# Gate and up products of a feed-forward layer: two matmuls of 256 columns joined into one of 512

### What is the reference?

```python
def swiglu(x, w_gate, w_up, w_down):
    return (jax.nn.silu(x @ w_gate) * (x @ w_up)) @ w_down

for l in range(DEPTH):
    h = h + 0.5 * swiglu(rms_norm(h, ffn1_norm[l]), ffn1_w_gate[l], ffn1_w_up[l], ffn1_w_down[l])
    h = h + hybrid_mixer(...)
    h = h + 0.5 * swiglu(rms_norm(h, ffn2_norm[l]), ffn2_w_gate[l], ffn2_w_up[l], ffn2_w_down[l])
```

### What was edited?

The transposed x is laid out so that the upper half and the remainder of one chunk adjoin. One matmul of 512 columns multiplies the upper weights by both; its two halves land in the two halves of one bank. The remainder of the weights by the upper half of x, 256 columns, adds into the first half of that bank. A bank now holds one column half f of gate or up, so a group fills all four banks of W. VectorE adds the two halves of each bank with a reduction into `gate_sum` and `up_sum` in SBUF; silu and the hidden product read these, 256 columns at a time, where they read banks of 512 before. TensorE runs f = 0 of gate and up, then f = 1, and the first half of the next group waits for the sums of the first half of this one. `used` of a gate chunk is counted after its second half. In the tail of a stage the calls are in the same order as in `group`. The diff, cut to its core:

```diff
-        xT_hi = at("xT_hi", [P, KC, SEQ], F32R)
-        xT_lo = at("xT_lo", [P, KC, SEQ], F32R)
+        xT_both = at("xT_both", [P, KC, 2, SEQ], F32R)
+        xT_hi, xT_lo = xT_both[:, :, 0], xT_both[:, :, 1]
 ...
-        sg = at("sg", [P, 2, 512])
-        hb = at("hb", [P, 512])
+        gate_sum = at("gate_sum", [P, 2, SEQ])
+        up_sum = at("up_sum", [P, 2, SEQ])
+        sg = at("sg", [P, 2, SEQ])
+        hb = at("hb", [P, 2, SEQ])
         hT_hi = at("hT_hi", [P, 2, 2, SEQ], F32R)
         hT_lo = at("hT_lo", [P, 2, 2, SEQ], F32R)
 ...
-            def ffn(c0, last):
-                def silu(parity, consumed):
-
-                    act.wait_ge(used, consumed.v)
-                    s.activation(sg[:, parity, :], W[:, 2 * parity, :], ACT.Silu).then_inc(ff["sg"], 1)
-
+            def ffn(c0, g0, last):
+                def silu(f, n):
+
+                    act.wait_ge(ff["gate"], (n + (f + 1)).v)
+                    s.activation(sg[:, f, :], gate_sum[:, f, :], ACT.Silu).then_inc(ff["sg"], 1)
+
 ...
-            def ffn(c0, sg0, last):
-
-                def hidden(parity, consumed, n):
-
-                    dve.wait_ge(used, consumed.v)
-                    dve.wait_ge(ff["sg"], n.v)
-                    v.tensor_tensor(hb[:], W[:, 2 * parity + 1, :], sg[:, parity, :], ALU.mult)
+            def ffn(c0, g0, last):
+
+                def gate_sums(f, sm, n):
+
+                    dve.wait_ge(sm, n.v)
+                    v.tensor_reduce(gate_sum[:, f, :], W[:, 2 * f, :].rearrange("p (h t) -> p t h", h=2), AX, ALU.add).then_inc(ff["gate"], 1)
+
+                def up_sums(f, sm, n):
+                    dve.wait_ge(sm, n.v)
+                    v.tensor_reduce(up_sum[:, f, :], W[:, 2 * f + 1, :].rearrange("p (h t) -> p t h", h=2), AX, ALU.add)
                     v.drain().then_inc(ff["h"], 1)
-                    hi, lo = (t[:, parity].rearrange("p a t -> p (a t)") for t in (hT_hi, hT_lo))
-                    v.tensor_copy(hi, hb[:])
+
+                def hidden(parity, f, n):
+                    dve.wait_ge(ff["sg"], (n + (f + 1)).v)
+                    v.tensor_tensor(hb[:, f, :], up_sum[:, f, :], sg[:, f, :], ALU.mult)
                     v.drain()
-                    v.tensor_tensor(lo, hb[:], hi.bitcast(F32), ALU.subtract)
+                    hi, lo = hT_hi[:, parity, f, :], hT_lo[:, parity, f, :]
+                    v.tensor_copy(hi, hb[:, f, :])
+                    v.drain()
+                    v.tensor_tensor(lo, hb[:, f, :], hi.bitcast(F32), ALU.subtract)
                     v.drain().then_inc(ff["hT"], 1)
 
-                rest(c0 + 3)
+                def group(parity, n, c, freed=None):
+
+                    gate_sums(0, ff["first"], n + 1)
+                    up_sums(0, ff["first"], n + 2)
+                    hidden(parity, 0, n)
+                    gate_sums(1, used, c + 1)
+                    if freed is not None:
+                        rest(freed)
+                    up_sums(1, used, c + 2)
+                    hidden(parity, 1, n)
+
+                group(0, g0, c0, c0 + 3)
                 rest(c0 + 4)
-                hidden(0, c0 + 2, sg0 + 1)
                 with dve.Fori(0, (FF_GROUPS - 3) // 2) as i:
                     for t in range(2):
                         c = (c0 + (2 + 3 * t)).plus(i, 6)
-                        rest(c + 3)
+                        group(1 - t, (g0 + 2 * (t + 1)).plus(i, 4), c, c + 3)
                         rest(c + 4)
-                        hidden(1 - t, c + 2, (sg0 + (t + 2)).plus(i, 2))
                         rest(c + 5)
 ...
             def ffn(c0, h0, call, norm_count, midway=None):
 
-                def up(c, bank, first=False):
-                    pe.wait_ge(lo_ready, (c + 1).v)
+                def columns(c, f, bank, first=False):
+
                     hi, lo = w_hi[split_slot(c)], w_lo[split_slot(c)]
-                    for f in range(2):
-                        for kc in range(KC):
-                            if first and f == 0:
-                                wait_block(call, 0, kc)
-                            cols = slice(kc * FF_COLS + f * P, kc * FF_COLS + (f + 1) * P)
-                            last = exact_w(W[:, bank, f * SEQ:(f + 1) * SEQ], hi[:, cols], lo[:, cols], kc)
-                    last.then_inc(used, 1)
-
-                def exact_w(out, hi, lo, kc):
-                    t.matmul(out, hi, xT_hi[:, kc, :], start=(kc == 0), stop=False)
-                    t.matmul(out, hi, xT_lo[:, kc, :], start=False, stop=False)
-                    return t.matmul(out, lo, xT_hi[:, kc, :], start=False, stop=(kc == KC - 1))
+                    for kc in range(KC):
+                        if first:
+                            wait_block(call, 0, kc)
+                        cols = slice(kc * FF_COLS + f * P, kc * FF_COLS + (f + 1) * P)
+                        wide, narrow = W[:, bank, :], W[:, bank, 0:SEQ]
+                        if kc < KC - 1:
+                            t.matmul(wide, hi[:, cols], xT_both[:, kc].rearrange("p h t -> p (h t)"), start=(kc == 0), stop=False)
+                            t.matmul(narrow, lo[:, cols], xT_hi[:, kc, :], start=False, stop=False)
+                        else:
+                            t.matmul(narrow, lo[:, cols], xT_hi[:, kc, :], start=False, stop=False)
+                            last = t.matmul(wide, hi[:, cols], xT_both[:, kc].rearrange("p h t -> p (h t)"), start=False, stop=True)
+                    return last
+
+                def up(c, n, first=False):
+
+                    for f, i in ((0, 0), (1, 0), (0, 1), (1, 1)) if first else ((0, 0), (0, 1), (1, 0), (1, 1)):
+                        if i == 0 and not first:
+                            pe.wait_ge(ff["h"], (n + (f + 1 - 2)).v)
+                        if f == 0:
+                            pe.wait_ge(lo_ready, (c + (i + 1)).v)
+                        columns(c + i, f, 2 * f + i, first and f == 0 and i == 0).then_inc(used if f else ff["first"], 1)
 
 ...
-                up(c0, 0, True)
-                up(c0 + 1, 1)
-                first = True
+                up(c0, h0, True)
+
                 def group(c, j_par, n, first):
 
-                    pe.wait_ge(ff["h"], n.v)
-                    up(c, 2 * (1 - j_par))
-                    up(c + 1, 2 * (1 - j_par) + 1)
+                    up(c, n)
                     down(c + 2, j_par, n, first, False)
-                group(c0 + 2, 0, h0 + 1, True)
-                group(c0 + 5, 1, h0 + 2, False)
+                group(c0 + 2, 0, h0 + 2, True)
+                group(c0 + 5, 1, h0 + 4, False)
                 with pe.Fori(0, (FF_GROUPS - 3) // 2) as i:
                     for p in range(2):
-                        group((c0 + (8 + 3 * p)).plus(i, 6), p, (h0 + (3 + p)).plus(i, 2), False)
-                down(c0 + (FF_CHUNKS - 1), 0, h0 + FF_GROUPS, False, True, midway)
+                        group((c0 + (8 + 3 * p)).plus(i, 6), p, (h0 + 2 * (3 + p)).plus(i, 4), False)
+                down(c0 + (FF_CHUNKS - 1), 0, h0 + 2 * FF_GROUPS, False, True, midway)
 
```

More of the change, by code:

```diff
@@ L348, in build_program @@
         od = {n: sem("od_" + n) for n in ("pad", "tp", "tr", "xc", "hi", "lo", "gates", "ri", "nla", "exp", "m2", "sqrt", "h", "out_hi", "done", "sp", "sp2")}
-        rt = {n: sem("rt_" + n) for n in ("logitsT", "logits_sb", "logits", "max", "exp", "chosen", "ranks", "counts", "ready")}
+        rt = {n: sem("rt_" + n) for n in ("logitsT", "logits_sb", "logits", "max", "exp", "chosen", "ranks", "ready")}
         me = {n: sem("me_" + n) for n in ("xp", "pick", "ga", "xe", "pt", "pte", "sg", "h", "tr", "hT", "y", "sc")}
@@ L353, in build_program @@
         rm = {n: sem("rm_" + n) for n in ("ssd", "std", "rs", "xa", "xd", "acc0", "x0", "x1a")}
-        ff = {n: sem("ff_" + n) for n in ("sg", "h", "hT")}
-        mx = {n: sem("mx_" + n) for n in ("in", "sq", "ss", "std", "ng", "copied", "blank", "qkp", "qkd", "dup", "qkt", "qkta", "is", "relu",
-                                          "bias", "wide", "decay", "decay_sb", "z", "e", "ln", "nlf", "s", "sb", "p", "t", "te", "o", "at", "x", "cg", "ib")}
+        ff = {n: sem("ff_" + n) for n in ("first", "gate", "sg", "h", "hT")}
+        mx = {n: sem("mx_" + n) for n in ("in", "sq", "ss", "std", "copied", "blank", "qkp", "qkd", "dup", "qkt", "qkta", "is", "relu",
+                                          "bias", "wide", "decay", "decay_sb", "z", "ln", "s", "sb", "p", "t", "te", "o", "at", "cg", "ib")}
         ov = [{n: sem(f"ov{i}_" + n) for n in ("landed", "free", "tensor", "scalar", "vector")} for i in range(DEPTH)]
@@ L699, in transposed @@
                     act.wait_ge(xt_ps, turned_already(call) + q + 1)
-                    s.activation(xT_hi[:, 2 * q:2 * q + 2, :].rearrange("p a t -> p (a t)"), W[:, q, :], ACT.Copy).then_inc(xt_hi_s, 1)
+                    s.activation(xT_hi[:, 2 * q:2 * q + 2, :], W[:, q, :].rearrange("p (a t) -> p a t", a=2), ACT.Copy).then_inc(xt_hi_s, 1)
```

(48 more changed lines are left out.)

### Where does the old version spend its time?

The page is one execution under the profiler, slowest core; times in us unless marked ns, Lnnn a source line. Parts: engine busy times, 40 slices in busy tenths (PEclk is TensorE's granted clock), DMA queues, the critical chain, the costliest instruction groups (busy, mean ns, idle before and its releaser), DMA issues.

```text
span 2361.2 us, 29276 instructions
## 1 busy us (share of the span) xinstructions
PE 2166.3 (92%) x12373; PEld 1516.5 (64%) x12373; DVE 915.6 (39%) x1211; ACT 735.1 (31%) x956; POOL 85.7 (4%) x102
## 2 busy tenths in 40 slices
PE   8869999998785899998869999999999999998999
PEld 6454343333374443333329998878999998887998
DVE  4750000000466100000025557755545545864554
ACT  4631000000254100000014335644334334564332
POOL 2000000000000000000010002000000000200000
PEclk9979999999897899999989999999999999999999
DMA  7088999999826999999995555316554554414551
GB/s 264 27 354 372 427 427 427 428 427 428 322 80 253 380 427 428 427 428 427 426 356 187 188 174 161 123 57 198 179 191 159 184 186 156 153 54 158 181 186 63
DMA packets 167162, 618.32 MB, mean 262 GB/s; under 512 B 7496, under 2 KB 116176, under 8 KB 142480
## 3 DMA queue, kind: packets, MB, share of 16 engines
q1 hardware_dynamic: 164784, 612.00, 67.4%
q0 software_dynamic: 2272, 4.81, 0.8%
HBM read 615.73 MB, written 1.05 MB: 261 GB/s over the span
## 4 chain that ended last, share of the span: by engine, by line
PE 73%; DMA 15%; DVE 6%; ACT 2%; DVEq 1%; issue 1%; ACTq 0%
PE W L1968 18%; DMA moe_own<-in_moe_w 15%; PE W L2131 7%; PE W L2133 7%; PE W L2132 7%; PE acc L1853 4%; PE acc L1854 4%; PE acc L1857 4%; PE W L1815 4%; PE W L1816 4%; PE W L1817 4%; PE W L1952 2%; PE acc L1961 1%; DVE w_lo L1119 1%; PE acc L2304 1%
## 5 line engine op out<-in xcount | busy, mean ns | idle before, releaser
L1119 DVE TENSOR_TENSOR w_lo<-raw,w_hi 128x2048 fp32r<-128x2048 f32 (+2 forms) x216 | 459.1, 2130 | 439.1 <-ACT w_hi L694 437.9
L694 ACT ACTIVATE w_hi<-raw 128x2048 fp32r<-128x2048 f32 (+2 forms) x216 | 382.6, 1773 | 534.0 <-PE W L2133 303.9
L2131 PE MATMUL W<-xT_hi,w_hi 128*128 128x256 f32 x1408 | 400.0, 284 | 0.9 <-DVE xT_lo L1151 0.8
L2133 PE MATMUL W<-xT_hi,w_lo 128*128 128x256 f32 x1408 | 399.1, 283 | 0.0
L2132 PE MATMUL W<-xT_lo,w_hi 128*128 128x256 f32 x1408 | 399.0, 283 | 0.0
L1385 DVE TENSOR_TENSOR hid<-W,hid 128x512 f32<-128x512 f32 x32 | 22.1, 692 | 742.4 <-PE W L1968 742.4
L2131 PEld LDWEIGHTS W<-xT_hi,w_hi 128*128 128x128 f32 x1408 | 270.4, 192 | 3.0 <-issue 1.4
L2132 PEld LDWEIGHTS W<-xT_lo,w_hi 128*128 128x128 f32 x1408 | 270.5, 192 | 1.4
L2133 PEld LDWEIGHTS W<-xT_hi,w_lo 128*128 128x128 f32 x1408 | 270.4, 192 | 0.0
L1815 PE MATMUL W<-w_hi,xT_hi 128*128 128x474 f32 (+1 forms) x400 | 155.2, 388 | 6.5 <-DVE w_lo L1119 4.8
L1968 PE MATMUL W<-moe_split,xe 128*64 128x512 f32 x672 | 150.5, 595 | 10.9 <-DMA moe_split<-in_moe_w 9.5
(11 more groups left out here) (361 smaller groups left out, 2682.3 us busy)
## 6 DMA issues: line engine op xcount, KB each, us to landing
moe_own<-in_moe_w SPq DMA_DIRECT2D x60, 2048.0 KB, 31.9
moe_split<-in_moe_w SPq DMA_DIRECT2D x60, 2048.0 KB, 31.4
moe_raw<-in_moe_w SPq DMA_DIRECT2D x54, 2048.0 KB, 30.4
raw<-in_ffn_w_gate SPq DMA_DIRECT2D x44, 1024.0 KB, 5.3
raw<-in_ffn_w_up SPq DMA_DIRECT2D x44, 1024.0 KB, 5.4
raw<-in_ffn_w_down SPq DMA_DIRECT2D x44, 1024.0 KB, 4.9
moe_xt<-in_moe_w SPq DMA_DIRECT2D x18, 2048.0 KB, 32.7
raw<-in_w_in SPq DMA_DIRECT2D x32, 948.0 KB, 4.9
```

The source lines that it names most:

```text
L694: s.activation(w_hi[split_slot(c)][:, 0:cols], raw[slot_of(c)][:, 0:cols], ACT.Copy).then_inc(hi_ready, 1)
L1119: v.tensor_tensor(w_lo[split_slot(c)][:, 0:cols], raw[slot_of(c)][:, 0:cols], w_hi[split_slot(c)][:, 0:cols].bitcast(F32), ALU.subtract).t ...
L2131: t.matmul(out, hi, xT_hi[:, kc, :], start=(kc == 0), stop=False)
L2133: return t.matmul(out, lo, xT_hi[:, kc, :], start=False, stop=(kc == KC - 1))
```

### How fast was the old version?

| what | value |
|---|---|
| median of 3 runs | 2363.1 us (2362.72 to 2375.41) |
| the profiled execution, its own time | 2363.0 us |
| its span | 2361.2 us |
| mean granted clock of TensorE | 0.969 |
| TensorE matmul busy | 2166.3 us (92%) |
| TensorE weight load busy | 1516.5 us (64%) |
| VectorE busy | 915.6 us (39%) |
| ScalarE busy | 735.1 us (31%) |
| the three gate and up matmul lines | 400.0, 399.1 and 399.0 us |

### What was predicted before the run?

TensorE was taken to bound the four feed-forward stages. Vanished matmuls would save 15 to 18 us, less some 2 us at stage starts, with sums and splits hidden, giving 2347 us, range 2336 to 2360.

### Faster or slower?

New time over old: 0.9958, so close to no change.

The changed kernel takes 2354.81 us (median of 20 runs, 2350.5 to 2362.08); the kernel before takes 2365.15 us in the same rounds (20 runs, 2361.43 to 2375.51). The ratio is 0.9958, 95% interval 0.9947 to 0.9970: 10.3 us or 0.42% faster, by the interval 0.30 to 0.53%. The profiled execution took 2352.65 us; its span is 2350.9 us, 10.3 us less than before. Of the 20 runs 12 lie at 2350.5 to 2356.0 us, as the profiled one does, and 8 at 2359.6 to 2362.1 us with a slightly lower mean granted clock (0.963 to 0.964, the others 0.967 to 0.971); of the kernel before 17 lie at 2361.4 to 2366.4 us and 3 at 2374.5 to 2375.5 us, and the medians of the two lower clusters, 2364.9 and 2353.0 us, are 11.9 us apart.

What follows compares the result with a forecast made beforehand.

Steps and rivals of the forecast that it cites:

- What bounds the stage: Feed-forward stages: TensorE sets the pace, busy all 90.00 us of a stretch; only matmul pitch or a new wait moves the end.
- the fixed part of a matmul: Gate and up matmuls: 1408 matmuls and their weight loads vanish, 11 to 13 ns each, saving 15 to 18 us.
- The sums on VectorE: Four two-half sums per group, 690 ns each, some 2.8 us; VectorE would reach some 75% busy and should hide.
- the single set of banks: All four banks belong to one group; one half's up sum is needed only about 9 us later, so it should hide.
- release and need of a weight buffer: Weight splits come later; about 8 us between release and need for some 6 us of work, which should hide.
- The 2 us set aside for slower starts: Start of each feed-forward stage: perhaps 1 us lost at each, some 2 us in all.
- The strongest way to slower: Late splits or the single bank set stall TensorE 1 us in each of 44 groups: 44 us against 16 gained, about 2391 us.
- Range and chances: Whole kernel: 2347 us, range 2336 to 2360; chances 0.71 faster by over 0.5%, 0.2 within, 0.09 slower.

### Why the prediction held, and which term was too large

**What bounds the stage** (TensorE, busy for all of a stretch of 90 us) was read rightly. The changed kernel's TensorE is also busy for 90.00 us of that stretch, at full clock, so every nanosecond of matmul pitch counts.

**The main cause of the gain is the fixed part of the matmuls that vanished.** Joining two matmuls of 256 columns into one of 512 leaves the columns and takes away 32 matmuls and weight loads per group. A group of 256 hidden columns went from 16.98 to 16.72 us, 0.26 us in each of 44 groups, 11.4 us; the measured medians differ by 10.3 us (ratio 0.9958, interval 0.9947 to 0.9970). With six of eight joined matmuls in each bank taken apart again, and all else left, a group went back to 16.86 us and the kernel to 2358.82 us. Whether the fixed part is the matmul's own or its weight load's, which vanished with it, no run separates.

**The term that was too large is the fixed part of a matmul, 11 to 13 ns, from which 15 to 18 us were worked out; it measured 7.5 ns.** It was the difference between pitches that were read from rows of matmuls of one size (227 ns for 512 columns, 119 for 256), as if these held in any order. The change alternates matmuls of 512 columns (wide) and 256 (narrow), and a pair of them takes 352 ns where those pitches make 347. Before, the same columns took 360 ns in three matmuls, so a pair saves 7.5 ns (0.24 us of a group in 32 pairs), not 11 to 13. That the alternation does it, and not the operands, was shown by order alone: with seven wide, eight narrow and one wide in each bank the wide ones went at 226 ns where a group begins, the narrow at 120 ns, and a group took 16.61 us. The missing part is thus 0.11 us per group, 4.8 us in 44 groups. It is paid by the wide matmuls: in the changed kernel's trace from 1660 to 1770 us a wide one between narrow ones takes 236 ns on average, and a narrow one between wide ones 117 ns. Why a wide one costs more there stays open.

The trace of the kernel before already had the sign, where the down product follows the last narrow matmul of gate and up (timeline of TensorE):

```profile
1336.69 0.28 PE L2133 MATMUL W<-xT_hi,w_lo 128*128 128x256 f32 x1
1336.81 0.40 PE L1853 MATMUL acc<-w_hi,hT_hi 128*128 128x512 f32 x1
...
1337.74 0.62 PE L1857 MATMUL acc<-w_hi,hT_lo 128*128 128x512 f32 x2
```

The first four wide matmuls there take 0.93 us (1336.81 to 1337.74), 233 ns each; the twelve from which 227 ns was read stand at the end of the down product. These four write to other banks and read other operands than gate and up, so it is not the joined operands that cost more.

The Trainium skill, page "TensorE: Matmul & The Clock Gate", section "Back-to-back issue gap", says that in a stream of weight loads and matmuls the spacing is set by both; no run here tells the two apart. The same section gives columns / 2.4 + 2.5 ns for an isolated matmul at full clock. By that formula joining two would save 2.5 ns and the change, as an estimate from that page, 3.5 us; here 512 columns took 227 ns, 256 took 120, and the groups gave 11.4 us: the formula is too low for this stream of weight loads and matmuls, and the measurement decides.

**The sums on VectorE and the single set of banks did not hold TensorE up, as forecast.** A sum takes 687 ns (690 were taken from another reduction), and VectorE is busy for 70% of the stretch (75% were expected). Some 6 us of work had been counted between release and need of a weight buffer, 8 us apart; for an up chunk it took 5.9 of 8.1 us, and the chunk was ready 2.1 us before its use. TensorE waited 1.7 us in all ahead of wide matmuls. The 2 us set aside for slower starts were not lost: from the first matmul of the first stage to its third group it takes 28.21 us where it took 28.71, about what two groups of gate and up save.

**The strongest way to slower, a stall of 1 us in each group, did not come.** In the 32 repeats of a group, each 16.72 us long, the matmuls follow each other without a gap.

**Range and chances.** 2354.81 us lies in the range of 2336 to 2360, 8 us above the 2347 forecast. The forecast's own terms, 15 to 18 us gained less 2 us at the starts, give 2347 to 2350 us, so 2347 was the low end of its sum. About 5 us of the 8 is the alternation, and 2 us is the kernel before, which measured 2365.15 us over 20 runs and not the 2363.1 us of the first three. The gain of 0.42% lies within half a per cent, which had been given 0.20, while more than half a per cent had been given 0.71: the likeliest outcome by the forecast did not come. The groups' 11.4 us lie just under half a per cent of the time before, 11.8 us; with the pair at 352 ns that chance was too high.

**What moves the single profile.** Of the 10.3 us between the first two profiles, 13.15 us were gained from the first feed-forward matmul on (2361.2 - 1245.65 = 1115.55 us to 2350.9 - 1248.50 = 1102.40 us) and 2.85 us lost before it. Nothing ties the loss to the change: the kernel before, profiled twice, starts its feed-forward stages at 1245.65 and at 1250.43 us, and the layout of x put in alone left the time at a ratio of 1.0001 (0.9988 to 1.0014). Of the gain beyond the groups' 11.4 us, 1.7 us, about 0.7 us lies between the two stages of the second layer and more, about 1.2 us, where the first layer's last stage meets the second layer's first. There 32 transposes took 3.84 us where they had taken 5.47, at a granted clock of 1.00 in their first 2.6 us where it had been 0.72. Whether the change makes such placements of the low clock more or less frequent stays open: no run here tells it.

### What carries over to other kernels?

Where TensorE is busy without a gap, read the pitch from distances between starts: here each matmul of 256 or 512 columns cost about 13 ns beyond its columns (2 x 120 - 227), so joining two that share weights pays, and half sums can go to an engine that has time. Take the pitch from rows of the mix that will run, since alternating 256 and 512 columns gave back three tenths of what rows of one size would save (a group of 16.72 us where 16.61 were possible, from 16.98 before), and check what a new order asks of the stage's first inputs: seven wide matmuls in a row won 0.11 us a group and lost about 0.6 us at each start. For changes of this size compare the period of a repeated group, which was equal to 0.01 us in all 32 repeats of a group in each kernel, and not two single spans: those of the kernel before, 2361.2 and 2366.2 us, are 5 us apart.

### What did the runs show of the hardware that was not expected?

A matmul of 512 columns (wide) behind one of 256 (narrow) is paid for over several matmuls: with seven wide, eight narrow and one wide matmul in each bank, the first seven wide ones of a group, behind the wide matmuls of the down product, took 1.58 us (226 ns each), and eight wide ones behind eight narrow ones took 1.84 us (230 ns each). A narrow one right behind wide ones is in turn cheaper, 110 to 120 ns.

Where the low clock falls differs between kernels, and between two profiles of one. Thirty-two transposes between two stages (timeline of TensorE) took, in the kernel before and in the changed one:

```profile
1798.48 5.47 PE L1805 MATMUL W<-inv_root,x 128*128 128x128 f32 x32 [2.25 <-DVE inv_root L1511]
```

```profile
1795.77 3.84 PE L1826 MATMUL W<-inv_root,x 128*128 128x128 f32 x32 [2.25 <-DVE inv_root L1516]
```

The granted clock was 0.72 in the first 2.6 us of the former and 1.00 in the same part of the latter; a second profile of each repeats it (0.69 and 1.00). The Trainium skill, page "TensorE: Matmul & The Clock Gate", section "What's actually happening", says that the chip's watch on activity runs freely and does not restart with the kernel, so the point of the rise differs from run to run; the two starts of the unchanged kernel, 1245.65 and 1250.43 us, with a granted clock of 0.94 and 0.90 between 640 and 700 us, agree with that.
